# Staging two weight units of the next expert in a mixture-of-experts loop

### What does this kernel compute?

```python
def moe_ffn(h, router_w, router_b, w1, b1, w2, b2):
    logits = h @ router_w + router_b
    top_vals, top_idx = lax.top_k(logits, TOP_K)
    gates = jax.nn.softmax(top_vals, axis=-1)
    ...
    def expert_block(args):
        xe, e = args
        hid = xe @ w1[e] + b1[e]
        gate = jnp.minimum(hid[:, :D_EXPERT], SWIGLU_LIMIT)
        up = jnp.clip(hid[:, D_EXPERT:], -SWIGLU_LIMIT, SWIGLU_LIMIT)
        act = gate * jax.nn.sigmoid(SWIGLU_ALPHA * gate) * (up + 1.0)
        return act @ w2[e] + b2[e]
    ...
    return jnp.zeros((n + 1, d), h.dtype).at[row_tok].add(yb)[:n]
```

### What does the change do?

Units 4 and 5 (w2) of every expert after the first land in two staging slots instead of in their own. GpSimd copies them to their own slots once TensorE has used these for the block before, and then gathers the rows; with a second block of the same expert it copies the slot onto itself. TensorE waits for the copy (`homed`) instead of the landing. The staged units of the second expert are loaded right behind the first expert's; from the third expert on a staged unit is loaded once the one before has been copied home, ahead of units 0 to 3 of the same expert, and for the last expert behind them. The room comes from buffers of the first half, so many small tiles move: the normalised rows of the router now lie where the expert biases were, and ScalarE waits for the biases (`bias_chain`, `bias_moved`) first. The first two experts keep their places (`later`), where before it was the first alone. At the end the embedding weights go to the staging slots. VectorE's loop itself stays as it was; the clearing of `y_parts` stands directly ahead of it.

```diff
-        slot_at = [region(UNIT) for _ in range(6)]
+        ring_at = [region(UNIT) for _ in range(6)]
+        hT_at = region(KD * TOK)
+        qkv_at = region(FT * TOK)
+        u_at = region(KD * TOK)
+        ring_at += [hT_at + UNIT * i for i in range(3)]
...
+        STAGED = (4, 5)
...
+            def load(at, u, src):
+                dst = view(ring_at[at], 2 if u < 4 else 4, 2 * D if u < 4 else D)
+                sp.dma_start(dst, src).then_inc(landed[uslot[u]], 16)
...
+            for u in STAGED:
+                sp.wait_ge(landed[uslot[u]], 16 * (before[uslot[u]] + 1))
+                load(2 + u, u, unit_src(1, u))
 
             sp.wait_ge(sem("tables_ready"), 1)
...
+            through = blocks_through(96)
+            for u in range(4):
+                sp.wait_ge(used[uslot[u]], through)
+                load(u, u, unit_src(1, u))
...
-            with sp.Fori(0, NE - 1) as e:
-                through = sp.value_load(tab[0:1, bass.ds(96 + e, 1)], min_val=1, max_val=MAXB)
...
-                for u in range(6):
-                    s = uslot[u]
-                    sp.wait_ge(used[s], through)
...
+            def expert_weights(place, order):
+                two_before, one_before = blocks_through(place + 94), blocks_through(place + 95)
...
+                for u in order:
+                    if u in STAGED:
+                        sp.wait_ge(homed[u - 4], two_before + 1)
+                    else:
+                        sp.wait_ge(used[uslot[u]], one_before)
                     src = w1[bass.ds(expert * 4 + u, 1)] if u < 4 else w2[bass.ds(expert * 2 + u - 4, 1)]
+                    load(2 + u if u in STAGED else u, u, src.rearrange("a p k n -> p (a k) n"))
+
+            with sp.Fori(2, NE - 1) as place:
+                expert_weights(place, (4, 5, 0, 1, 2, 3))
+            expert_weights(NE - 1, range(6))
...
-            with pool.Fori(0, nb) as b:
-                pool.wait_ge(sem("list_ready"), b + 1)
-                pool.wait_ge(sem("xselT_ready"), b + 1)
+            def gather(b):
+
+                pool.wait_ge(sem("list_ready"), b)
+                pool.wait_ge(sem("xselT_ready"), b)
...
+            gather(1)
+            with pool.Fori(1, nb) as b:
+                at = pool.value_load(tab[0:1, bass.ds(b, 1)], min_val=0, max_val=NE - 1)
+                pool.reg_mov(moved_by, (pool.snap(place_before, min_val=0, max_val=NE - 1) + at & 1) * (2 * UNIT))
+                pool.reg_mov(place_before, at)
+                source = pool.snap(moved_by, min_val=0, max_val=2 * UNIT)
+                for u in STAGED:
+                    pool.wait_ge(used[uslot[u]], b)
+                    pool.wait_ge(landed[uslot[u]], at * 16 + 16 * (before[uslot[u]] + 1))
+                    pool.sem_inc(sem("gather_begun"))
+                    for c in range(ring_at[u], ring_at[u] + UNIT, 512):
+                        m = pool.tensor_copy(arena[:, c:c + 512], arena[:, bass.ds(source + c, 512)])
+                    m.then_inc(homed[u - 4], 1)
+                gather(b + 1)
...
                 for u in range(4, 6):
                     s = uslot[u]
-                    w = slots[s].rearrange("p k n -> p (k n)").rearrange("p (k n) -> p k n", k=4)
-                    pe.wait_ge(landed[s], e * 16 + 16 * (before[s] + 1))
+                    w = view(ring_at[u], 4, D)
+                    pe.wait_ge(homed[u - 4], b + 1)
...
+            act.wait_ge(sem("bias_chain"), 5)
+            act.wait_ge(sem("bias_moved"), 32)
             for tt in range(3):
...
             take_list(1)
+            for part in y_parts:
+                dve.memset(part, 0.0).then_inc(sem("ysb_ready"), 2 if part is y_parts[2] else 1)
             with dve.Fori(0, nb) as b:
```

More of the change, by code:

```diff
@@ L100, in sem @@
             return sems[name]
-        arena_words = 53000
+        arena_words = 53192
         arena = ctx.enter_context(nc.sbuf_tensor("arena", [P, arena_words], F32))
@@ L122, in hybrid_layer @@
         UNIT = 4096
-        slot_at = [region(UNIT) for _ in range(6)]
+        ring_at = [region(UNIT) for _ in range(6)]
[3 more added lines that the diff above has]
+        ring_at += [hT_at + UNIT * i for i in range(3)]
+        after_ring = ring_at[8] + UNIT
+        spare_at = region(460)
+        slot_at = [ring_at[4], ring_at[5], ring_at[0], ring_at[1], ring_at[2], ring_at[3]]
         FRONT_SLOTS = 2
@@ L236, in hybrid_layer @@
         dng = colsT[:, 120:121]
[L239 to L274, removed]
@@ L292, in hybrid_layer, with within, take @@
-        Ebc = moe(P // 2).bitcast(BF16)
-        g_sb, u_sb, s_sb, a_sb = moe(512), moe(512), moe(512), moe(512)
-        actT = moe(4, P)
+        def within(at, end):
+            top = [at]
+            def take(*dims):
+                n = int(np.prod(dims))
+                v = view(top[0], *dims) if len(dims) > 1 else arena[:, top[0]:top[0] + n]
+                top[0] += n
+                assert top[0] <= end, (top[0], end)
+                return v
+            return take
+        h2T = view(gate_at, KD, TOK)
@@ new lines, in hybrid_layer @@
+        h2 = view(v_at, 3, D)
+        b12 = arena[:, v_at:v_at + 2 * D]
+        b12c = arena[:, v_at + 2 * D:v_at + 3 * D].bitcast(BF16)
+        b12s = arena[:, big_at + D:big_at + 2 * D].bitcast(BF16)
+        ptok = view(big_at + 2 * D, 3, PLE)
+        rw = view(big_at + 2 * D + 3 * PLE, KD, NE)
+        rbias = small(NE)
+        cnt = rows_in[:, 0:32]
+        keys = rows_in[:, 32:64]
+        routing = within(ring_at[8], after_ring)
+        logit = routing(3, NE)
+        top8 = routing(3, 8)
@@ new lines, in hybrid_layer @@
+        idx8 = routing(3, 8)
+        idxf = routing(3, 8)
+        gates = routing(3, 8)
+        gsum = routing(3)
+        mask = routing(3, NE)
+        gmat = routing(3, NE)
+        pos = routing(3, NE)
+        etmp = routing(3, NE)
+        chosen = routing(3 * TOPK * NE)
+        chosen_g = routing(3 * TOPK * NE)
+        logitT = routing(TOK)
+        Psel1 = routing(3, SLOTS)
+        xsel = routing(512)
+        kept = within(after_ring, spare_at + 460)
+        pT = kept(2, TOK)
+        gmT = kept(TOK)
@@ new lines, in hybrid_layer @@
+        token_ids = small(2).bitcast(BF16)
+        gate_col = small(1)
+        early = within(big_at, big_at + D)
+        posT = early(TOK)
+        PgT = early(TOK // 2).bitcast(BF16)
+        early(32)
+        xselT = early(KD, SLOTS)
+        later = within(v_at, v_at + 3 * D)
+        not_after = later(NE)
+        place = later(NE)
+        Eb = later(SLOTS)
+        Eb3 = later(SLOTS // 2).bitcast(BF16)
+        Eb3f = later(SLOTS)
+        posb = later(3, SLOTS)
+        tab = later(160).bitcast(I32)
@@ new lines, in hybrid_layer @@
+        Psel = later(3, SLOTS // 2).bitcast(BF16)
+        gated = later(TOK)
+        row_rest = later(TOK)
+        Ebc = later(P // 2).bitcast(BF16)
+        token_list = later(SLOTS).bitcast(I32)
+        xg = later(KD, SLOTS)
+        y_parts = [later(256).bitcast(BF16) for _ in range(3)]
+        looped = within(x_at, x_at + 3 * D)
+        g_sb, u_sb, s_sb, a_sb = looped(512), looped(512), looped(512), looped(512)
+        actT = looped(4, P)
+        y_rest = looped(512)
+        tail_sig = [view(ring_at[8] + 3 * D + 512 * i, 512) for i in range(2)]
@@ L295, in hybrid_layer @@
+        ple_moved = view(big_at + 512, 512)[0:64]
         xsel_by_k = xsel.rearrange("s (h m k) -> s h k m", h=2, k=2)
@@ L297, in hybrid_layer @@
         h2_by_k = h2.rearrange("s t (u p k) -> s t u k p", u=4, k=2)
[L298 to L302, removed]
         fng = view(region(D), D)
-        ptok = view(v_at + 2 * D, 3, PLE)
-        b2 = view(x_at, D)
-        pT = moe(2, TOK)
+        wp = view(ring_at[8], 2, D)
+        b2 = view(ring_at[8] + 2 * D, D)
+        gate_halves = [view(ring_at[6 + c], KD, 512) for c in range(2)]
+        STAGED = (4, 5)
         h3T = h2T
@@ L355, in hybrid_layer @@
         landed = [sem(f"weights_landed{s}") for s in range(6)]
+        homed = [sem(f"weights_home{u}") for u in range(2)]
         used = [sem(f"weights_used{s}") for s in range(6)]
@@ L456, in _ @@
             sp.wait_ge(sem("stored"), 16)
-            sp.dma_start(rw.rearrange("p (u k) e -> p u (k e)", k=2), t["router_w"][0].rearrange("(u p k) e -> p u (k e)", p=P, k=2)).then_inc(sem("router_in"), 16)
             sp.dma_start(rbias, t["router_b"].broadcast_to([P, NE])).then_inc(sem("router_in"), 16)
             sp.dma_start(g2_by_k.rearrange("p (u k) -> p u k", k=2), t["norm2_g"][0].rearrange("(u p k) -> p u k", p=P, k=2)).then_inc(sem("router_in"), 16)
+            for i in range(3):
+                sp.wait_ge(sem(f"S0_stored{i}"), 32)
             sp.dma_start(b12[0:NE, 0:2 * D], t["moe_b1"][0]).then_inc(sem("router_in"), 16)
-            sp.wait_ge(sem("S0_stored2"), 32)
-            sp.dma_start(ptok[:, 0:2, :], t["p_prompt"][0, 0].rearrange("(a p) d -> p a d", p=P)).then_inc(sem("ple_in"), 16)
```

(81 more changed lines are left out.)

40 lines of the change are left out of this document (5 added, 35 removed).

### Where does the old version spend its time?

The page is one execution under the profiler, slowest core; times in us unless marked ns, Lnnn a source line. Parts: engine busy times, 40 slices in busy tenths (PEclk is TensorE's granted clock), DMA queues, the critical chain, the costliest instruction groups (busy, mean ns, idle before and its releaser), DMA issues.

```text
span 1590.2 us, 25123 instructions
## 1 busy us (share of the span) xinstructions
PE 1491.1 (94%) x8022; PEld 690.3 (43%) x8023; DVE 515.5 (32%) x1106; ACT 298.9 (19%) x492; POOL 409.3 (26%) x2384
## 2 busy tenths in 40 slices
PE   7999999999999999989899988999998899999898
PEld 5677776676676533222233322223332233322233
DVE  4665323234562452212222221222222222322233
ACT  3224222132410211101111110111111111111123
POOL 1321202012101224422424232333333233423300
PEclk9999999999999999999999999999999999999999
DMA  5234221225584859999969999979999988999971
GB/s 181 103 112 140 95 79 54 85 76 177 184 259 154 324 222 429 428 429 429 429 288 429 429 428 429 428 302 430 429 429 429 428 356 375 429 429 429 428 272 34
DMA packets 72034, 477.64 MB, mean 300 GB/s; under 512 B 7530, under 2 KB 18339, under 8 KB 47331
## 3 DMA queue, kind: packets, MB, share of 16 engines
q1 hardware_dynamic: 68982, 466.99, 71.8%
q0 software_dynamic: 2480, 8.98, 2.0%
q10 hardware_dynamic: 528, 1.05, 0.2%
HBM read 470.12 MB, written 6.62 MB: 300 GB/s over the span
## 4 chain that ended last, share of the span: by engine, by line
PE 61%; DMA 33%; DVE 3%; ACT 2%; issue 1%; POOL 0%; SPq 0%; DVEq 0%; ACTq 0%; POOLq 0%
PE ps L662 59%; DMA arena<-in_moe_w 32%; PE ps L1121 1%; DMA arena<-in_w_in 1%; DVE arena L1651 1%; DMA arena<-in_state_delta 1%; DVE arena L1568 0%; DVE arena L1648 0%; ACT arena L1313 0%; DVE arena L1713 0%; DMA arena<-in_x_prompt 0%; PE ps L855 0%; DVE arena L1652 0%; PE ps L795 0%; PE ps L1183 0%
## 5 line engine op out<-in xcount | busy, mean ns | idle before, releaser
L662 PE MATMUL ps<-arena 128*64 128x512 f32 (+11 forms) x7678 | 1447.0, 461 | 82.2 <-DMA arena<-in_moe_w 72.3
L662 PEld LDWEIGHTS ps<-arena 128*64 128x64 f32 (+7 forms) x7678 | 648.4, 144 | 870.4 <-issue 555.0
L652 POOL COPY arena<-arena 128x8 f32 x2240 | 317.5, 207 | 657.1 <-issue 657.1
L1933 DVE TENSOR_SCALAR arena<-ps 128x512 f32<-128x512 f32 x35 | 24.2, 692 | 377.6 <-PE ps L662 377.6
L1439 ACT ACTIVATE arena<-arena 128x512 f32<-128x512 f32 x35 | 22.0, 630 | 418.6 <-DVE arena L1933 418.6
L1444 ACT ACTIVATE arena<-ps,arena 128x512 bf16<-128x512 f32 x35 | 24.0, 687 | 271.4 <-PE ps L662 263.3
L1952 DVE SCALAR_TENSOR_TENSOR arena<-ps,arena 128x512 f32<-128x512 f32 x35 | 26.3, 752 | 115.8 <-ACT arena L1444 115.8
L1947 DVE SCALAR_TENSOR_TENSOR arena<-ps,arena 128x320 f32<-128x320 f32 x35 | 17.2, 491 | 109.6 <-PE ps L662 109.5
L1439 ACT ACT_TABLE_LOAD x35 | 44.9, 1283 | 10.3 <-DVEq L1911 9.7
L1441 ACT ACTIVATE arena<-ps 128x512 f32<-128x512 f32 x35 | 20.9, 597 | 104.4 <-PE ps L1121 104.4
L587 POOL TENSOR_TENSOR arena<-arena 128x1024 f32<-128x1024 f32 (+1 forms) x3 | 6.0, 1990 | 118.8 <-ACT arena L1334 118.8
(11 more groups left out here) (287 smaller groups left out, 648.3 us busy)
## 6 DMA issues: line engine op xcount, KB each, us to landing
arena<-in_moe_w SPq DMA_DIRECT2D x192, 2048.0 KB, 23.1
arena<-in_w_in SPq DMA_DIRECT2D x15, 2048.0 KB, 10.9
arena<-in_state_delta POOLq DMA_DIRECT2D x16, 512.0 KB, 6.5
arena<-in_w_proj_a SPq DMA_DIRECT2D x2, 2048.0 KB, 11.4
out_sd_s<-arena SPq DMA_DIRECT2D x8, 512.0 KB, 5.7
arena<-in_w_proj_b SPq DMA_DIRECT2D x2, 2048.0 KB, 10.8
arena<-in_w_out SPq DMA_DIRECT2D x2, 2048.0 KB, 8.1
arena<-in_ple_gate_w SPq DMA_DIRECT2D x2, 2048.0 KB, 26.9
```

The costliest lines, as they stand in the source:

```text
L652: m = pool.tensor_copy(xg[:, :, s0 + i:s0 + i + 1], h2T[:, :, bass.ds(token, 1)])
L662: return pe.matmul(out, lhsT, rhs, start=first, stop=last, skip_group_check=True)
L1933: TS(g_sb, ps[:, GATE_B, :], LIMIT, None, ALU.min).then_inc(sem("glu_gate_ready"), 1)
```

### How long did it take before?

| what | value |
|---|---|
| median of the timed executions | 1594.42 us |
| the profiled execution: its own time, its span | 1592.04 us, 1590.2 us |
| TensorE busy | 1491.1 us (94%) |
| VectorE, ScalarE, GpSimd busy | 515.5, 298.9, 409.3 us |
| weights of the experts: loads, KB each, median from issue to landing | 192, 2048 KB, 23.1 us |
| chain that ended last | PE 61%, DMA 33%, DVE 3%, ACT 2% |

### Did it help?

Change in run time: +1.0%.

The changed kernel took 1612.09 us (median of 7 runs) against 1595.8 us for the kernel before on the same chips: 1.0102 times as long, 95% interval 1.0078 to 1.0126, or 16 us. Its profiled execution took 1613.59 us with a span of 1611.8 us, 21.6 us more than the span before. The two groups of runs spread by 8 to 9 us each, so the traces are read for where the time goes, and the ratio for how much it is.

A forecast was written before the change was run, and what follows sets the result against it. The prediction took the weight DMA, near 429 GB/s, to set the expert loop's pace (29.4 us an expert); +7.5 us behind second blocks and +4 us at the end gave about 1605 us, range 1592 to 1616, slower 0.70.

The forecast's parts named there:

- The change doesn't speed up the middle: Expert loop: units 0 to 3 still follow six loads apart; behind a second block unit 0 awaits release by the same matmuls.
- Three times 2.5 us behind second blocks: Weight DMA: next staged load waits for use and copy, roughly 2.5 us beyond what the queue holds; three times, 7.5 us.
- The end: +4 us: Last block: late copy and gather delay gate column; first output part near 1533 instead of 1528.6 us, saved waits already counted.
- The rival that the copies slow other work: Raised in the follow-ups, not the forecast: copies slow other work through shared memory, wherever they run; no chance given.
- The rival that the new layout costs the time: Raised in the follow-ups, not the forecast: buffer layout and first-half waits cost the time; no chance given.

### Why was the prediction right, and what it sized wrongly?

The forecast was 1605 us, 10.6 us slower (its terms, 7.5 and 4 us, make 1605.9); measured were 16 us (1612.09 against 1595.8 us, ratio 1.0102, 1.0078 to 1.0126). The main cause is the copy home as a wait of the weight DMA, as forecast. The next staged unit can be loaded only when TensorE has used the slot and GpSimd has copied into it (4.67 us a unit); behind each of the three second blocks (of experts with more than 64 tokens) this opened a second hole in the DMA's work, and the time lost there rose from 11.5 to 16.3 us each. With the copies cut to an eighth it was 11.4 us again, and the kernel took 1594.93 us, 0.9996 times the kernel before.

**"The change doesn't speed up the middle": right.** In both kernels the DMA has two loads left behind unit 3 of an expert, and then stands until the second block releases unit 0. It is all the same whether those two loads are w2 of this expert or of the next. With two places for w2 and no copies at all, the kernel took 1.0002 times the time before (0.9985 to 1.0019). Room for two units of w1 instead, loaded in the order of use, brought 7 to 9 us (0.9944, 0.992 to 0.9968).

**"Three times 2.5 us behind second blocks": the mechanism right, the size half.** The forecast let the next staged load wait 2.5 us for use and copy. Measured are 4.8 us each, 14.4 us in all. The copy of unit 4 was put at 4.3 us (the cast that it went by, 1.88 us for half the words, gives 3.8) and took 4.67; it began when unit 4 was used and opened a hole of 2.9 us, near the 2.5. Thin places in the loads behind it, which the forecast left out, are about 1 us more at the first second block, and about 1 us was not located. That the second unit's copy can hold up the DMA too shows in the kernel that waited for one eighth of each copy only, but for the second unit behind all copies of the first: its loss behind second blocks stayed at 13.0 us, where it was 11.4 with seven eighths of the copies left out.

**Left out: the first staged load of the loop.** There too a copy comes before the load, and the DMA moved next to nothing from 598 to 602 us. That cost about 3.7 us in the trace; with the copies cut to an eighth it was gone (from the first transposes to unit 3 of the fourth block 71.5 us, before the change 72.3, after it 76.0).

**"The end: +4 us": each part right in kind, the sum wrong.** The forecast set three saved waits, 4 us, against a last gather that comes late and holds up the first output part, and kept 4 us of loss. The three saved waits came to 4.0 us. The late gather delayed the first output part by 6.0 us against the transposes of the last block. But what comes behind it was 2.1 us shorter, so that the end took as long as before (105.7 and 105.8 us from unit 3 of the last expert but one). Of these 2.1 us 1.5 are one group of matmuls, which took 5.13 us before at a granted clock of 0.73 and 3.65 us after at 1.00; without that the end would have lost some 1.4 us, an estimate from these rows. With the gather put ahead of the last copies the end took 100.4 us: the late gather is worth 5.3 us.

**The rival that the copies slow other work falls.** The pace of 29.4 us per expert held in every run, also with GpSimd busier than in the changed kernel (624 instead of 576 us from 640 us on).

**The rival that the new layout costs the time falls.** With w2 loaded straight home in the same layout the kernel took 1.0001 times the time before (0.9985 to 1.0017).

What the trace lost more behind second blocks and at the first staged load adds up to 18.1 us (14.4 + 3.7); the medians differ by 16.3 us. The 3.8 us by which the loop began later in the trace after are not counted: in the four traces with the changed kernel's first half the loop's first transposes come between 586.9 and 592.8 us, and the one profile of the kernel before, at 584.3 us, is of an execution 3.8 us faster than the median of its group. A cost of the first half below some 2.7 us (the upper end of the interval with w2 straight home) is not excluded.

That 1605 came as near as it did is in part luck: the 4 us of the end, which the trace doesn't have, stand in the sum for the 3.7 us of the first staged load, which it left out.

### What carries over to other kernels?

In this loop, which the DMA limits, more slots helped only where the DMA stood still, and not by the whole load. By an estimate a slot is worth at most the difference between its load and the time by which the slot that the DMA then stands at comes free later: here 4.9 us against 3.65 us, or 2.5 us for two slots at each stall, of which 1.0 to 1.5 us were measured. Ask which release the next load waits for, and put the room and the order of loads there. A copy between landing and use cost nothing that showed where it ran beside a full queue, and stood on the path where a load waited for it: two copies of 9.3 us together cost 4.8 us behind each stall and 3.7 us at the start. In the last block, what the same engine did next (here a gather that no block used any more) came late as well.

### What did the hardware show that was not expected?

VectorE instructions became slower beside the copies, though the pace between landings stayed 29.4 us. Groups of instructions by line with shapes apart, 600 to 1500 us (line, engine, operation, tiles, count | busy us, mean ns | idle before), of the kernel before, of the kernel after, and of the kernel in the new layout with w2 loaded straight home and no copies:

```profile
L1952 DVE SCALAR_TENSOR_TENSOR arena<-ps,arena 128x512 f32<-128x512 f32 x32 | 24.1, 752 | 108.3 <-ACT arena L1444 108.3
L1954 DVE TENSOR_TENSOR arena<-arena 128x512 bf16<-128x512 f32 x32 | 23.2, 726 | 22.3 <-ACT arena L1446 22.3
...
L1949 DVE TENSOR_REDUCE arena<-arena 128x1 f32<-128x320 f32 x33 | 16.0, 486 | 1.1
...
L1797 DVE TENSOR_SCALAR arena<-arena 128x64 bf16<-128x64 f32 x64 | 12.9, 240 | 0.0
```

```profile
L1856 DVE TENSOR_SCALAR arena<-arena 128x64 bf16<-128x64 f32 x66 | 38.9, 627 | 0.0
L2012 DVE TENSOR_TENSOR arena<-arena 128x512 bf16<-128x512 f32 x33 | 29.5, 895 | 23.0 <-ACT arena L1505 23.0
L2010 DVE SCALAR_TENSOR_TENSOR arena<-ps,arena 128x512 f32<-128x512 f32 x32 | 24.0, 750 | 108.3 <-ACT arena L1503 108.3
...
L2007 DVE TENSOR_REDUCE arena<-arena 128x1 f32<-128x320 f32 x32 | 15.6, 486 | 1.1
```

```profile
L1981 DVE TENSOR_TENSOR arena<-arena 128x512 bf16<-128x512 f32 x33 | 24.0, 726 | 23.0 <-ACT arena L1474 23.0
...
L1825 DVE TENSOR_SCALAR arena<-arena 128x64 bf16<-128x64 f32 x66 | 13.3, 241 | 0.0
```

The TENSOR_SCALAR of 128x64 went from 240 to 627 ns and the TENSOR_TENSOR with two inputs in SBUF from 726 to 895 ns; the reduction and the operation that reads one input from PSUM stayed at 486 and 750 ns. Without the copies the new layout has 241 and 726 ns, so it is the copies that slowed them. The Trainium skill, "SBUF — State Buffer", section "Who interferes with whom", says that `tensor_scalar` can enter a 2-port mode, in which whoever issues first holds the port pair that VectorE and GpSimd share for the whole instruction; that a VectorE instruction with two SBUF inputs contends with a GpSimd instruction that reads SBUF; and that `tensor_reduce` never contends on trn2. These rows agree, with GpSimd's copies of 0.58 us each (16 in 9.34 us) beside them; in which mode the TENSOR_SCALAR ran, no row shows.

With a branch around the matmuls of w2, and the read of the next expert's number moved ahead of them, TensorE stood for 1.2 us a block; with a branch around those of units 0 and 1, and the read behind w2 as before, it lost nothing (24.97 us a block). Whether the branch or the read costs the time was not tried apart.
